# Second block's attention of a two-block layer: tiles of rows 14 and 15 and of 128 tokens, decay bias as a rounded half and a remainder

**Profiler page.** How to read it: one execution, slowest core, us unless ns; L and a number is a source line. 1 busy time by engine, 2 the same in 40 slices (tenths; PEclk the granted TensorE clock), 3 DMA queues, 4 the chain that set the end, 5 groups by cost and what they waited for, 6 DMA issues and landing times.

```text
span 2089.7 us, 39199 instructions
## 1 busy us (share of the span) xinstructions
PE 1995.3 (95%) x15158; PEld 1894.3 (91%) x15158; DVE 1308.3 (63%) x1647; ACT 989.4 (47%) x1430; POOL 139.1 (7%) x149
## 2 busy tenths in 40 slices
PE   4299999999999999999999999999999999999997
PEld 2299999999999999998889999999999999988885
DVE  7886886675666534444447663666677667665554
ACT  3055555554645544444444544644454444444443
POOL 0000000000002000000004111000001000000000
PEclk8599999999999999999999999999999999999998
DMA  9966665474455555544444555256555655665553
GB/s 375 356 210 234 245 200 158 159 284 152 151 183 181 160 173 164 179 142 141 140 140 151 199 185 181 92 171 199 183 170 181 199 181 171 207 205 189 192 191 121
DMA packets 179904, 391.64 MB, mean 187 GB/s; under 512 B 11955, under 2 KB 17632, under 8 KB 177376
## 3 DMA queue, kind: packets, MB, share of 16 engines
q1 hardware_dynamic: 178800, 388.03, 56.5%
q10 hardware_dynamic: 1024, 2.51, 0.3%
HBM read 388.39 MB, written 2.10 MB: 187 GB/s over the span
## 4 chain that ended last, share of the span: by engine, by line
PE 90%; DVE 6%; ACT 2%; issue 1%; DMA 1%; SPq 0%; DVEq 0%; POOLq 0%; POOL 0%; ACTq 0%
PE acc L764 20%; PE acc L766 20%; PE acc L765 20%; DVE ada_acc L1703 2%; PE acc L1156 2%; PE acc L1155 2%; PE psum_y L764 2%; PE psum_x L764 2%; PE psum_y L766 2%; PE psum_y L765 2%; PE psum_x L766 2%; PE psum_x L765 2%; PE acc L1157 2%; DVE ada_first L1703 2%; PE psum_y L1156 1%
## 5 line engine op out<-in xcount | busy, mean ns | idle before, releaser
L1709 DVE TENSOR_TENSOR w_lo<-raw,w_hi 128x1024 fp32r<-128x1024 f32 (+1 forms) x644 | 809.9, 1271 | 650.5 <-ACT w_hi L1204 648.0
L1204 ACT ACTIVATE w_hi<-raw 128x1024 fp32r<-128x1024 f32 (+1 forms) x644 | 671.7, 1050 | 839.1 <-PE acc L766 549.9
L764 PE MATMUL acc<-act_hi,w_lo 128*128 128x258 f32 (+2 forms) x3424 | 973.7, 284 | 5.1 <-DVE act_lo L1703 2.1
L765 PE MATMUL acc<-act_lo,w_hi 128*128 128x258 f32 (+2 forms) x3424 | 963.2, 281 | 0.0
L766 PE MATMUL acc<-act_hi,w_hi 128*128 128x258 f32 (+2 forms) x3424 | 963.2, 281 | 0.0
L764 PEld LDWEIGHTS acc<-act_hi,w_lo 128*128 128x128 f32 x3424 | 646.1, 189 | 16.2 <-issue 14.4
L765 PEld LDWEIGHTS acc<-act_lo,w_hi 128*128 128x128 f32 x3424 | 645.0, 188 | 0.7 <-issue 0.5
L766 PEld LDWEIGHTS acc<-act_hi,w_hi 128*128 128x128 f32 x3424 | 644.8, 188 | 0.0
L764 PE MATMUL psum_x<-act_hi,w_lo 128*128 128x258 f32 x352 | 99.7, 283 | 4.7 <-DVE w_lo L1709 4.7
L764 PE MATMUL psum_y<-act_hi,w_lo 128*128 128x258 f32 x352 | 99.6, 283 | 0.0
L766 PE MATMUL psum_y<-act_hi,w_hi 128*128 128x258 f32 x352 | 99.6, 283 | 0.0
(11 more groups left out here) (298 smaller groups left out, 2241.4 us busy)
## 6 DMA issues: line engine op xcount, KB each, us to landing
raw<-in_w_in SPq DMA_DIRECT2D x272, 512.0 KB, 3.6
raw<-in_w_ffn_up SPq DMA_DIRECT2D x176, 512.0 KB, 4.4
raw<-in_w_ffn_down SPq DMA_DIRECT2D x88, 512.0 KB, 3.6
raw<-in_w_out SPq DMA_DIRECT2D x64, 512.0 KB, 4.1
raw<-in_w_ada SPq DMA_DIRECT2D x32, 512.0 KB, 8.0
ada_w<-in_w_ada SPq DMA_DIRECT2D x32, 512.0 KB, 7.6
ada_x<-in_w_ada SPq DMA_DIRECT2D x16, 1024.0 KB, 6.0
raw<-in_w_attn_o SPq DMA_DIRECT2D x16, 512.0 KB, 3.7
```

What stands on the lines that cost most here:

```text
L764: pe.matmul(out, w_lo, a_hi, start=c == 0, stop=False)
L765: pe.matmul(out, w_hi, a_lo, start=False, stop=False)
L1204: act.activation(M.hi[s][:, 0:job.width], M.raw[s][:, 0:job.width], ACT.Copy).then_inc(M.hi_ready[s], 1)
L1709: dve.tensor_tensor(M.lo[s][:, 0:job.width], M.raw[s][:, 0:job.width], M.hi[s][:, 0:job.width].bitcast(FP32), ALU.subtract).then_inc(M.lo_ ...
```

**Starting point.**

- time, median of 3 runs: 2088.34 us (2087.8 to 2092.57)
- profiled execution: 2091.54 us, its span 2089.7 us
- TensorE matmul busy: 1995.3 us, 95%, 15158 instructions
- VectorE busy: 1308.3 us, 63%
- ScalarE busy: 989.4 us, 47%
- GpSimd busy: 139.1 us, 7%
- chain that ended last: PE 90%, DVE 6%, ACT 2%

**Computes.**

```python
def forgetting_attention(q, k, v, logf):       # 8 heads of 128
    c = jnp.cumsum(logf, axis=1)
    for each block of queries:
        s = einsum('bqhd,bkhd->bhqk', q, k) * scale
        bias = c[query] - c[key]
        s = where(pos[query] >= pos[key], s + bias, -inf)
        p = softmax(s)
        o = einsum('bhqk,bkhd->bqhd', p, v)

def mixer_block(h, ...):
    q, k, v, f_logit, u, g_attn, g_pool = split(h @ w_in + b_in)
    attn = forgetting_attention(q, k, v, log_sigmoid(f_logit))
    m = sigmoid(g_attn) * (attn @ w_attn_o) + sigmoid(g_pool) * (pool @ w_pool_o)
    return m @ w_out
```

**Change tried.** Queries come in tiles of 128 rows from row 16 (144 keys), 128 rows from row 144 (272 keys), and the two rows 14 and 15, with 16 keys. The key's part of the decay is no longer one float32 product: ScalarE writes a copy rounded to the fp32r form (log_f_hi), VectorE the remainder (log_f_lo), each once for all heads, and TensorE adds two fp32r products. These come ahead of the query product. For the first tile they are 272 columns wide, although 144 are used, and for the two rows 16. The two rows' scores lie in the first tile's bank, at column 400, and are added to without a start of their own. Of the probabilities there are six blocks to transpose where there were eight, and the value product has five parts where it had four. The head's row of ones is held as fp32r. Tiles, masks, and the softmax's widths follow; left out below are the layout of the buffers, two new semaphores, and lines in which only the name of the tile list changes.

```diff
--- before.py
+++ after.py
@@ -62,6 +62,8 @@
 V1_BADA, V1_G, V1_QA, V1_KA, V1_QB, V1_KB, V1_KI, V1_N = 0, 48, 64, 65, 66, 67, 68, 69
 V2_PRE, V2_POST, V2_FFN, V2_QKV, V2_F, V2_UG, V2_PS, V2_N = 0, 16, 32, 48, 72, 73, 113, 121
 CT = 2 * FC
+FIRST = META + P
+TILES2 = ((META, 0, 0, FIRST, P), (FIRST, 512, FIRST, ROWS, P), (LIVE0, 400, FIRST + ROWS, META, 2))
 
 
 def ds(start, n):
@@ -263,7 +265,7 @@
     x = g_at + 32 * LIVE * 4
     M.o_hi = put("o_hi", [P, 8 * LIVE], F32R, x)
     M.o_lo = put("o_lo", [P, 8 * LIVE], F32R, x + 8 * LIVE * 4)
-    M.e8 = put("head_row", [HEADS, P], offset=x + 6 * LIVE * 4 + 16)
+    M.e8 = put("head_row", [HEADS, P], F32R, offset=x + 6 * LIVE * 4 + 16)
     M.fx = put("log_f", [HEADS, 2 * ROWS], offset=x + 14 * LIVE * 4 + 16)
     x = (x + 14 * LIVE * 4 + 16 + 2 * ROWS * 4 + 31) // 32 * 32
     M.ssum = put("sumsq", [P, ROWS], offset=x)
...
@@ -657,11 +663,11 @@
 
 
     pool.wait_ge(M.act_ready, M.mk["qkv2"] + 16)
-    for t, (c0, n, rows) in enumerate(((0, 144, P), (144, ROWS, P), (416, ROWS, 2))):
+    for row, _, c0, n, rows in TILES2:
         part = M.mask2[0:rows, c0:c0 + n]
         ch.step(pool.memset(part, 0.0))
         ch.step(pool.affine_select(out=part, in_=part, compare_op=ALU.is_ge, fill=NEG,
-                                   base=LIVE0 + t * P, pattern=[[-1, n]], channel_multiplier=1),
+                                   base=row, pattern=[[-1, n]], channel_multiplier=1),
                 wait=False)
     ch.wait()
     pool.memset(M.v_rows2[:, :], 0.0).then_inc(M.masks_done, 1)
@@ -990,28 +996,30 @@
 
     def c_rows():
         pe.wait_ge(M.c_ready, 1)
-        for t, n in enumerate((P, P, 2)):
-            ins = pe.transpose(M.X[0:n, 8 * t:8 * t + 8], M.fx[:, ROWS + LIVE0 + t * P:ROWS + LIVE0 + t * P + n],
+        for t, (row, _, _, _, n) in enumerate(TILES2):
+            ins = pe.transpose(M.X[0:n, 8 * t:8 * t + 8], M.fx[:, ROWS + row:ROWS + row + n],
                                ident[0:HEADS, 0:HEADS])
         ins.then_inc(M.cq_t, 1)
 
     panel(job["u2"], 1, {3: [c_rows]})
 
     def unit2(h, k_off):
-
-        tiles = ((0, 144, P), (144, ROWS, P), (512, ROWS, 2))
 
         def score():
             pe.wait_ge(M.q2_ready, h + 1)
             if isinstance(h, int) and h == 0:
                 pe.wait_ge(M.cq_ready, 1)
+                pe.wait_ge(M.fxl_ready, 1)
             else:
                 pe.wait_ge(M.pt2_a, h)
                 pe.wait_ge(M.pt2_d, h)
-            for t, (c0, n, rows) in enumerate(tiles):
-                out = M.X[0:rows, c0:c0 + n]
-                pe.matmul(out, M.q_st2[:, t * P:t * P + rows], M.qkv[:, ds(k_off, n)], start=True, stop=False)
-                ins = pe.matmul(out, M.e8[:, 0:rows], M.fx[:, ROWS:ROWS + n], start=False, stop=True)
+            for row, x, _, n, rows in TILES2:
+                wide = n if rows < P else ROWS
+                for fx in (M.fx_lo, M.fx_hi):
+                    pe.matmul(M.X[0:rows, x:x + wide], M.e8[:, 0:rows], fx[:, 0:wide],
+                              start=fx is M.fx_lo and rows == P, stop=False, skip_group_check=True)
+                ins = pe.matmul(M.X[0:rows, x:x + n], M.q_st2[:, row - LIVE0:row - LIVE0 + rows],
+                                M.qkv[:, ds(k_off, n)], start=False, stop=True, skip_group_check=True)
             ins.then_inc(M.s2_ready, 1)
 
         def v_rows():
@@ -1023,15 +1031,13 @@
 
         def probs_t():
             pe.wait_ge(M.p2_ready, h + 1)
-            pr = M.prob2
+            pr, t1 = M.prob2, FIRST
             transpose(M.X[:, 0:P], pr[:, 0:P])
-            transpose(M.X[:, P:2 * P], pr[:, 144:144 + P])
-            transpose(M.X[:, 2 * P:LIVE], pr[0:2, 416:416 + P], 2)
-            transpose(M.X[0:16, LIVE:LIVE + P], pr[:, 144 + 256:144 + 272])
-            transpose(M.X[0:16, LIVE + P:LIVE + P + 2], pr[0:2, 416 + 256:416 + 272], 2)
-            transpose(M.X[0:16, 512:512 + P], pr[:, P:144])
-            transpose(M.X[:, 512 + P:512 + 2 * P], pr[:, 144 + P:144 + 2 * P])
-            transpose(M.X[:, 512 + 2 * P:512 + LIVE], pr[0:2, 416 + P:416 + 2 * P], 2).then_inc(M.pt2_ready, 1)
+            transpose(M.X[:, P:2 * P], pr[:, t1:t1 + P])
+            transpose(M.X[0:META, 2 * P:3 * P], pr[:, P:FIRST])
+            transpose(M.X[0:META, 3 * P:3 * P + 2], pr[0:2, t1 + ROWS:t1 + ROWS + META], 2)
+            transpose(M.X[:, 512:512 + P], pr[:, t1 + P:t1 + 2 * P])
+            transpose(M.X[0:META, 512 + P:512 + 2 * P], pr[:, t1 + 2 * P:t1 + ROWS]).then_inc(M.pt2_ready, 1)
 
         def values():
             pe.wait_ge(M.pt2_a, h + 1)
@@ -1040,11 +1046,16 @@
             at_least(pe, M.o2_done, h)
             vr, pt = M.v_rows2, M.probT2
             z = 512
-            pe.matmul(M.Y[:, z:z + LIVE], vr[:, 0:P], pt[:, 0:LIVE], start=True, stop=False)
-            pe.matmul(M.Y[:, z:z + P], vr[0:16, P:2 * P], pt[0:16, LIVE:LIVE + P], start=False, stop=False)
-            pe.matmul(M.Y[:, z + P:z + LIVE], vr[:, P:2 * P], pt[:, LIVE + P:2 * LIVE], start=False, stop=False)
-            pe.matmul(M.Y[:, z + P:z + LIVE], vr[0:16, 2 * P:3 * P], pt[0:16, 2 * LIVE:2 * LIVE + 130],
-                      start=False, stop=True).then_inc(M.o2_ready, 1)
+            pe.matmul(M.Y[:, z + 2:z + LIVE], vr[:, 0:P], pt[:, 0:2 * P], start=True, stop=False,
+                      skip_group_check=True)
+            pe.matmul(M.Y[:, z + 2:z + 2 + P], vr[0:META, P:2 * P], pt[0:META, 2 * P:3 * P], start=False, stop=False,
+                      skip_group_check=True)
+            pe.matmul(M.Y[:, z:z + 2], vr[0:META, 0:P], pt[0:META, 3 * P:3 * P + 2], start=False, stop=False,
+                      skip_group_check=True)
+            pe.matmul(M.Y[:, z + 2 + P:z + LIVE], vr[:, P:2 * P], pt[:, 3 * P + 2:4 * P + 2], start=False, stop=False,
+                      skip_group_check=True)
+            pe.matmul(M.Y[:, z + 2 + P:z + LIVE], vr[0:META, 2 * P:3 * P], pt[0:META, 4 * P + 2:5 * P + 2],
+                      start=False, stop=True, skip_group_check=True).then_inc(M.o2_ready, 1)
 
         return {0: [score], 2: [v_rows], 4: [probs_t], 6: [values]}
 
@@ -1483,14 +1494,17 @@
                       lambda m: M.bgate[:, ds(i * 4 + m, 1)], 0.5, ACT.Tanh)
 
     panel(u2, 0, {2: [f_stored, f_logs]})
-    panel(u2, 1, {2: [u_stored(0)]})
-
-    tiles2 = ((0, 144, P), (144, ROWS, P), (416, ROWS, 2))
+
+    def log_f_hi():
+        act.wait_ge(M.c_ready, 1)
+        act.activation(M.fx_hi[:, :], M.fx[:, ROWS:2 * ROWS], ACT.Copy).then_inc(M.fxh_ready, 1)
+
+    panel(u2, 1, {2: [u_stored(0)], 3: [log_f_hi]})
 
     def exps2(h):
         def go():
             act.wait_ge(M.nm2_ready, h + 1)
-            for t, (c0, n, rows) in enumerate(tiles2):
+            for t, (_, _, c0, n, rows) in enumerate(TILES2):
                 part = M.prob2[0:rows, c0:c0 + n]
                 ins = act.activation(part, part, ACT.Exp, bias=M.nmax[0:rows, t:t + 1],
                                      accum_out=M.sums[0:rows, t:t + 1])
...
@@ -1997,9 +2011,12 @@
         dve.wait_ge(M.cq_ready, 1)
 
     panel(u2, 0, {4: [cumulated]})
-    panel(u2, 1, {7: [c_columns]})
-
-    tiles2 = ((0, 0, 144, P), (144, 144, ROWS, P), (512, 416, ROWS, 2))
+    def log_f_lo():
+        dve.wait_ge(M.fxh_ready, 1)
+        dve.tensor_tensor(M.fx_lo[:, :], M.fx[:, ROWS:2 * ROWS], M.fx_hi[:, :].bitcast(FP32), ALU.subtract
+                          ).then_inc(M.fxl_ready, 1)
+
+    panel(u2, 1, {5: [log_f_lo], 7: [c_columns]})
 
     def hooks2(h):
         def softmax_in():
@@ -2007,11 +2024,11 @@
             at_least(dve, M.pt2_ready, h)
             if isinstance(h, int):
                 dve.wait_ge(M.masks_done, 1)
-            for t, (x, p, n, rows) in enumerate(tiles2):
+            for t, (_, x, p, n, rows) in enumerate(TILES2):
                 ch.step(stt(M.prob2[0:rows, p:p + n], M.X[0:rows, x:x + n], M.cq[0:rows, ds(8 * t + h, 1)],
                             M.mask2[0:rows, p:p + n], ALU.add, ALU.add), wait=False)
             ch.wait()
-            for t, (x, p, n, rows) in enumerate(tiles2):
+            for t, (_, x, p, n, rows) in enumerate(TILES2):
                 ins = dve.tensor_reduce(M.nmax[0:rows, t:t + 1], M.prob2[0:rows, p:p + n], AX.X, ALU.max,
                                         negate=True)
             ins.then_inc(M.nm2_ready, 1)
...
@@ -2031,8 +2048,9 @@
         def probs_d():
             dve.wait_ge(M.pt2_ready, h + 1)
             at_least(dve, M.o2_ready, h)
-            dve.tensor_copy(M.probT2[:, LIVE + P:2 * LIVE], M.X[:, 512 + P:512 + LIVE])
-            dve.tensor_copy(M.probT2[0:META, LIVE:LIVE + P], M.X[0:META, 512:512 + P]).then_inc(M.pt2_d, 1)
+            dve.tensor_copy(M.probT2[:, 3 * P + 2:4 * P + 2], M.X[:, 512:512 + P])
+            dve.tensor_copy(M.probT2[0:META, 4 * P + 2:5 * P + 2], M.X[0:META, 512 + P:512 + 2 * P]
+                            ).then_inc(M.pt2_d, 1)
 
         return {4: [softmax_in], 6: [softmax_out], 7: [probs_d]}
 
```

(14 more changed lines are left out.)

**Forecast.** TensorE was taken to bound the eight panels; 2.18 us a head become about 1.0, so 1.2 less, 9.5 us for eight heads, minus 0.5 for switches: 9 us. Predicted 2079.3 us, range 2075.5 to 2084.5.

**Effect.** Run time stayed within half a per cent, down by 0.42%.

| | before | changed |
|---|---|---|
| time, median of 7 runs | 2090.8 us (2087.8 to 2092.57) | 2080.68 us (2079.46 to 2088.18) |
| ratio | | 0.9958, 95% interval 0.9948 to 0.9968 |
| profiled execution | 2091.54 us, span 2089.7 | 2088.18 us, span 2086.1 |
| PE matmul busy | 1995.3 us, 15158 instructions | 1991.1 us, 15158 instructions |
| DVE / ACT busy | 1308.3 / 989.4 us | 1302.5 / 987.8 us |

What follows compares the result with a forecast made beforehand.

Steps and rivals of the forecast that it cites:

- What bounds the stage: Eight gate panels of the second block: TensorE busy all 30 of 30 us; work taken from other engines is worth nothing by itself.
- The two-row tile: In each head's scores: the tile of two rows falls from 1.10 to about 0.35 us, as four short instructions.
- The split of the bias: In each head's scores: four wide rounded bias products take about 0.5 us, plus 0.1 for changing the kind of operand.
- strongest way to the other side: Four rounded/plain changes a head each expose a weight load, some 0.4 us, eating the whole gain: 2092 us; no own chance given.
- Transposes and values: In each head: two of eight transposes go, 0.16 us each; one more pair of short value-product instructions about cancels that.
- The half microsecond taken off for switches priced too low: Over all eight heads: 0.5 us deducted from the 9.5 us gain for switches perhaps priced too low, leaving 9 us.

**Why the prediction was right in its time and wrong in two terms.**

Forecast: 2079.3 us, 9 us less than the 2088.34 of the first three runs. Measured: 2080.68 beside 2090.8, ratio 0.9958 (0.9948 to 0.9968), which is 8.8 us less.

**Main cause.** The kernel is faster because TensorE, the engine that bounds this stage, has less to do for the two odd rows: a score tile with 16 keys instead of 272 (0.85 us less a head), and two 2-row transposes fewer (0.52 us less). With the new tiles alone, and the decay bias still one float32 product, the kernel took 2079.13 us, ratio 0.9939 (0.9922 to 0.9955), and its heads follow each other at 28.44 us, as the changed kernel's at 28.45 (before: 29.70).

**What bounds the stage.** Said: TensorE, for every microsecond, at full clock. Right: it is busy for 30.00 of 30 us before and after, at a granted clock of 1.00, and the 1.26 us taken from its scores, transposes and value products in each head come back whole in the distance of the heads, 1.25.

**The two-row tile.** Said: the two rows' scores, 1.10 us a head, become 0.35. Measured: 0.25, and this 0.85 us a head is the largest part of the gain.

**The split of the bias.** Said: the bias products of the two wide tiles, 1.08 us a head before, fall as four rounded ones to about 0.6, priced at the mean of an instruction in the panels (0.13 us) with 0.1 for changing between rounded and plain operands. This step was wrong. In the first tile the scores went from 0.77 to 0.98 us (with the 0.09 by which the gap ahead of them grew), in the second from 1.31 to 1.10; the sum, 2.08, did not move. By parts: the second tile's bias product fell from 0.65 to 0.44 us, but the first tile's stayed (0.43, then 0.44), its query product grew from 0.34 to 0.44, and the gap by 0.09. The query product came straight behind the panel's products of 128 rows before, and now comes behind the bias products of 8; that this order is what the 0.2 us were paid for is read from the starts and was not run by itself. The split alone, on the old tiles, gave a ratio of 0.9989 (0.9979 to 1.0), and what it gained (0.20 us a head) lay in the two-row tile, which the change empties anyway. About 0.1 us a head went to 128 unused columns of the first tile's products: without them the heads follow each other at 28.34 us instead of 28.45. The new products cost more than the mean not for their arithmetic but for their number of rows: products of 8 rows stand between products of 128, and at each such change the weight load does not run behind the product ahead of it. In the changed kernel it begins at 883.24 us together with its product; in the panel it begins 0.12 us ahead. With the three operands of the bias products (the head's row of ones and the two halves) filled up to 128 rows with zeros the scores fell from 2.24 to 1.47 us a head and the kernel to 2072.75 us, ratio 0.9913 (0.9896 to 0.9929). The prediction had named exposed weight loads as its strongest way to the other side, 0.4 us at each of four changes, but put them down to rounded against plain operands. With the rows made equal and those changes kept, 0.86 us a head is gone (gap included), and two instructions of a plain product and a rounded one behind them take 0.38 us together where three undisturbed ones take 0.36. Two weight loads at the end of the scores, both behind a short product of the two rows, begin with their product even with 128 rows everywhere; their cause is open.

The Trainium skill, page "TensorEngine Tiling (Array Packing)", section Tiling Modes, Key Properties, says that a change of the tiling mode drains TensorE, and has 32-row tiles among the modes. The traces agree if products of 8 and of 2 rows run in another mode than those of 128; which mode each ran in no row here shows.

**Transposes and values.** Said: a transpose costs 0.16 us, two go, one more pair of value products costs about as much, and the two cancel. Measured: -0.52 and +0.11 us. This step was wrong too. The 1.30 us that it divided by eight was the length up to the modelled end of the last transpose; by the starts the eight hold TensorE for 1.23. And a mean was again the wrong price: the two that went were changes from 128 rows to 2 and back. The eight old transposes with the three 2-row ones merely put last take 0.87 us instead of 1.23, and the heads come 0.34 us closer.

**Why the sum came out.** The split was priced 0.5 us a head too good, transposes and values together 0.4 too bad and the two-row tile 0.1 too bad; the errors cancelled (1.2 said, 1.25 measured), and that they did was luck. The half microsecond taken off for switches priced too low was far less than the 4 us by which the split missed over eight heads.

**What to carry to other kernels.**

Price a TensorE instruction by its neighbours, not by the mean of its group: between wide products of 128 rows one of 8 or 2 rows had its weight load and that of its successor in the open, at 0.14 us a change of the number of rows on the mean of the bias products. Read it from the starts of the weight loads: where they begin with their product instead of 0.12 us ahead and the number of rows changes there, try to pad the short operand with zero rows (it took 0.86 us a head off the scores here), or to put the short products side by side (0.36 off the transposes). And where a change has two parts, run each alone; here one part gave all of the gain.

**What the runs showed of the hardware that was not expected.**

- More rows were faster: the six bias products of a head with 128 rows instead of 8, 120 of them zero, and the query products between them, took 1.47 us instead of 2.24.
- The Trainium skill, page "TensorE: Matmul & The Clock Gate", says of small-K products, in the table of the section Why this matters for your kernels, that one of K=32 takes the time of one of K=128. That holds here for the product itself at 272 columns, 0.28 us long with 8 rows (the second of a pair) and 0.28 to 0.29 with 128; but where a product of 128 rows follows the one of 8, it starts 0.21 us later instead of 0.12.
- The same page, in its list of what overlaps, has a weight load run behind a product only where the row group differs; its step on LDWEIGHTS in Part 2 allows it for a load into the background weight buffer as well. Loads of 128 rows behind products of 128 rows begin 0.12 us ahead of their own product here, and those that change from 128 to 8 rows do not. That fits the second statement and not the first as it stands; the measurement decides.
- A rounded product of 144 columns started its successor after 0.17 us, one of 272 after 0.23 in the same place: the 128 columns less saved 0.06 us, so a column was no dearer at the lesser width.
